# Router input by column blocks, expert sums by pair, and norms by token tile in a two-block transformer kernel

**Profiler page.** How to read it: one execution, slowest core, us unless ns; L and a number is a source line. 1 busy time by engine, 2 the same in 40 slices (tenths; PEclk the granted TensorE clock), 3 DMA queues, 4 the chain that set the end, 5 groups by cost and what they waited for, 6 DMA issues and landing times.

```text
span 1952.9 us, 29392 instructions
## 1 busy us (share of the span) xinstructions
PE 1650.3 (85%) x11444; PEld 1367.9 (70%) x11444; DVE 733.3 (38%) x1565; ACT 677.6 (35%) x1147; POOL 795.4 (41%) x332
## 2 busy tenths in 40 slices
PE   5977787878987697787999888798979888879896
PEld 5857543445967543443998888797869788879885
DVE  5355311003545411003584343413338734442243
ACT  2442111111443211111446543354433466335442
POOL 2412000002512000001784447687857645648784
PEclk9988799998988799998999989899989999989998
DMA  6214299995214199996442235344534423254450
GB/s 239 83 58 173 99 421 422 422 422 226 98 65 172 44 412 422 422 422 289 161 167 108 106 108 205 130 175 168 193 112 171 143 98 128 91 195 179 153 192 22
DMA packets 55904, 386.54 MB, mean 198 GB/s; under 512 B 6256, under 2 KB 7664, under 8 KB 10480
## 3 DMA queue, kind: packets, MB, share of 16 engines
q1 hardware_dynamic: 55792, 385.01, 51.0%
HBM read 383.94 MB, written 1.05 MB: 197 GB/s over the span
## 4 chain that ended last, share of the span: by engine, by line
PE 52%; DMA 16%; DVE 11%; PEld 7%; ACT 5%; issue 4%; DVEq 3%; POOL 1%; ACTq 1%; PEldq 0%; SPq 0%
DMA slabs<-in_w_up 15%; PE ps_a L479 7%; PE ps_a L480 7%; PE ps_a L481 7%; PE ps_a L837 5%; PE ps_v L479 4%; PE ps_v L480 4%; PE ps_v L481 4%; PE ps_o L593 2%; PEld ps_v L479 2%; PEld ps_v L481 2%; PEld ps_v L480 2%; DVE ps_o L1819 2%; PE ps_o L862 2%; PE ps_v L887 1%
## 5 line engine op out<-in xcount | busy, mean ns | idle before, releaser
L1963 POOL TENSOR_TENSOR w_lo<-slabs,w_hi 128x1024 fp32r<-128x1024 f32 x328 | 795.1, 2432 | 1134.5 <-ACT w_hi L1017 1133.3
L1017 ACT CAST w_hi<-slabs 128x1024 fp32r<-128x1024 f32 x328 | 341.1, 1045 | 374.7 <-PE ps_v L481 263.6
L479 PE MATMUL ps_a<-xT_hi,w_hi 128*128 128x256 f32 (+1 forms) x1360 | 391.6, 288 | 5.6 <-POOL w_lo L1963 5.6
L480 PE MATMUL ps_a<-xT_lo,w_hi 128*128 128x256 f32 (+1 forms) x1360 | 386.4, 284 | 0.0
L481 PE MATMUL ps_a<-xT_hi,w_lo 128*128 128x256 f32 (+1 forms) x1360 | 386.1, 284 | 0.0
L479 PE MATMUL ps_v<-w_hi,xT_hi 128*128 128x256 f32 (+2 forms) x768 | 255.2, 332 | 44.1 <-DVE xT_lo L1372 19.5
L479 PEld LDWEIGHTS ps_a<-xT_hi,w_hi 128*128 128x128 f32 (+1 forms) x1360 | 261.5, 192 | 10.1 <-POOL w_lo L1963 6.4
L480 PEld LDWEIGHTS ps_a<-xT_lo,w_hi 128*128 128x128 f32 (+1 forms) x1360 | 261.4, 192 | 1.5 <-issue 1.4
L481 PEld LDWEIGHTS ps_a<-xT_hi,w_lo 128*128 128x128 f32 (+1 forms) x1360 | 261.2, 192 | 0.0
L480 PE MATMUL ps_v<-w_lo,xT_hi 128*128 128x256 f32 (+2 forms) x768 | 252.6, 329 | 0.0
L481 PE MATMUL ps_v<-w_hi,xT_lo 128*128 128x256 f32 (+2 forms) x768 | 252.3, 328 | 0.0
(11 more groups left out here) (259 smaller groups left out, 2390.7 us busy)
## 6 DMA issues: line engine op xcount, KB each, us to landing
slabs<-in_weights SPq DMA_DIRECT2D x162, 1024.0 KB, 4.8
slabs<-in_w_down SPq DMA_DIRECT2D x40, 1024.0 KB, 25.6
slabs<-in_w_gate SPq DMA_DIRECT2D x32, 1024.0 KB, 20.7
r<-in_w_gate SPq DMA_DIRECT2D x32, 1024.0 KB, 22.9
r<-in_w_up SPq DMA_DIRECT2D x32, 1024.0 KB, 22.1
slabs<-in_w_up SPq DMA_DIRECT2D x24, 1024.0 KB, 23.3
r<-in_w_down SPq DMA_DIRECT2D x16, 1024.0 KB, 23.1
xs<-in_w_up SPq DMA_DIRECT2D x8, 1024.0 KB, 26.0
```

The source lines that it names most:

```text
L479: mm(o, w[0], y[0], start=start, stop=False, skip_group_check=True)
L480: mm(o, w[0], y[1], start=False, stop=False, skip_group_check=True)
L1017: nc.scalar.copy(w_hi[:, j % STAGES, 0:n].rearrange("p (k n) -> p k n", n=src.shape[2]), src).then_inc(hi_ready, 1)
L1963: nc.gpsimd.tensor_tensor(lo, src, hi.bitcast(F32), ALU.subtract).then_inc(lo_ready, 1)
```

**Old kernel.**

- median of three runs: 1956.09 us (1953.38 to 1957.79)
- the profiled execution's own time, and its span: 1954.71 us, 1952.9 us
- TensorE matmul busy: 1650.3 us (85%)
- VectorE, ScalarE, GpSimd busy: 733.3, 677.6, 795.4 us
- chain that ended last: TensorE 52%, DMA 16%, VectorE 11%

**Reference program.**

```python
# first block, twice
h = h + hybrid_mixer(rms_norm(h, attn_norm[l]), ...)             # ends in concat @ w_o
xt = rms_norm(h, ffn_norm[l])
group_w, group_id = top_k(softmax(xt @ w_group), 1)              # one of 8 groups
top_logits, local_id = top_k(in_group(xt @ w_router), 2)         # 2 of its 4 experts
y[token] += gate * ((silu(xb @ w_gate[e]) * (xb @ w_up[e])) @ w_down[e])
h = h + y
x = rms_norm(h, final_norm)
# second block, twice
m = gates[0] * y_a + gates[1] * y_b + gates[2] * y_c
x = layer_norm(ALPHA * x + m @ w_o[l], ln1_g[l], ln1_b[l])
f = square(relu(x @ w_ff1[l] + b_ff1[l]))
x = layer_norm(ALPHA * x + f @ w_ff2[l] + b_ff2[l], ln2_g[l], ln2_b[l])
```

**Modification.** Seven things, all in the order and size of pieces of work:

- the router's input is transposed block by block (256 columns each) inside the mixer's output product, and the logits are summed block by block; ScalarE alone copies it out;
- the normed x for the gathers is no longer stored: its high and low parts are made from x and the scale directly, the low part behind the choice of groups;
- the slot matrix is built ahead of the choice of experts; its transposes come before the gathers, the gates' small products before the last two gathers;
- `ys` holds one pair. Its product and the add to x run in the next pair's loop (for the first pair, on zeros), and only the last pair's run behind the loop;
- the gated branches' sum is split into high and low parts pair of blocks by pair of blocks, as it is made;
- the norms give out token tile by token tile: the transposes follow each tile, the last feed-forward slab ends tile by tile, and the output is stored in two transfers;
- the reciprocal square root uses one step of third order and one of second order in place of three of second order.

```diff
+            def turn_split_x():
+                banks = [bank_v() for _ in range(4)]
+                for t in range(TT):
+                    pe.wait_ge(xs_ready, n_xs.up())
+                    for b in range(4):
+                        for kk in range(2):
+                            k = 2 * b + kk
+                            last = nc.tensor.transpose(banks[b][:, kk * SEQ + t * P:kk * SEQ + (t + 1) * P],
+                                                       x[:, t, k * P:(k + 1) * P], ident)
+                        if t == TT - 1:
+                            last.then_inc(v_full, 1)
...
-                for _ in range(4):
-                    output_half(1)
+                def router_input(b):
+                    pe.wait_ge(xs_ready, n_xs.up())
+                    bank = bank_a()
+                    for kk in range(2):
+                        for t in range(TT):
+                            k = 2 * b + kk
+                            last = nc.tensor.transpose(bank[:, kk * SEQ + t * P:kk * SEQ + (t + 1) * P],
+                                                       x[:, t, k * P:(k + 1) * P], ident)
+                    last.then_inc(a_full, 1)
+                output_half(1)
+                output_half(1)
+                router_input(0)
+                output_half(1)
+                router_input(1)
+                output_half(1)
+                router_input(2)
+                logits = bank_v()
+                def router(b):
+                    pe.wait_ge(xT_act, n_xa.up())
+                    for k in range(2 * b, 2 * b + 2):
+                        for t in range(TT):
+                            last = mm(logits[:, t * 40:(t + 1) * 40], xTm[:, k, t * P:(t + 1) * P], routew[:, k, :],
+                                      start=(k == 0 and t == 0), stop=(k == KD - 1), skip_group_check=True)
+                    return last
+                router(0)
+                router_input(3)
+                router(1)
+                router(2)
+                router(3).then_inc(v_full, 1)
...
+                        def combine(t):
+                            for n in range(2):
+                                if t == 0:
+                                    pe.wait_ge(m["y_free"], c * 4 + 2)
+                                pe.wait_ge(m["comb_free"], c * 4 + 2 * t + n + 1)
+                                mm(ps_o[:, n, :], sgT_pair[:, t * P:(t + 1) * P], ys[:, 0, n * BANK:(n + 1) * BANK],
+                                   start=True, stop=True).then_inc(m["comb_full"], 1)
...
                         for j in range(PER_PAIR + 2):
                             if j < PER_PAIR:
                                 gate_up(j)
                             if 1 <= j <= PER_PAIR:
                                 turn_hidden(j - 1)
+                            if j < TT:
+                                combine(j)
                             if j >= 2:
                                 down(j - 2)
...
-                            for pair in range(PAIRS):
-                                last = mm(ps_v[:, i, :], sgT[:, pair, t * P:(t + 1) * P],
-                                          ys[:, pair, n * BANK:(n + 1) * BANK],
-                                          start=(pair == 0), stop=(pair == PAIRS - 1))
-                            last.then_inc(m["v_full"], 1)
+                            mm(ps_v[:, i, :], sgT_pair[:, t * P:(t + 1) * P], ys[:, 0, n * BANK:(n + 1) * BANK],
+                               start=True, stop=True).then_inc(m["v_full"], 1)
...
+                    if i == 15:
+                        w = [half_weights(1, D) for _ in range(2)]
+                        for t in range(TT):
+                            for k in range(2):
+                                for n in range(2):
+                                    last = mm3(banks[2 * t + n], both(xT, ALL, 2 * (i % 4) + k, slice(t * P, (t + 1) * P)),
+                                               both(w[k], ALL, 0, slice(n * BANK, (n + 1) * BANK)), False, k == 1)
+                                    if k:
+                                        last.then_inc(v_full, 1)
...
-                pe.drain().then_inc(v_full, 4)
...
# ScalarE and VectorE, mixture
-                    nc.scalar.copy(xn[0][:, t, :], xs[:, t, :]).then_inc(xT_hi, 1)
+                    f(xn[0][:, t, :], x[:, t, :], ACT.Copy, scale=rstd[:, t:t + 1]).then_inc(xT_hi, 1)
...
                 rms_scale(4)
-                turned(KD, lambda k: vec("ffn_norm", KD * l + k))
-                normed().then_inc(xn_ready, 1)
...
+                ve.sem_inc(xn_ready, 1)
...
                 ve.drain().then_inc(oh_ready, 1)
+                for t in range(TT):
+                    ve.wait_ge(xT_hi, n_hi.up())
+                    v_.scalar_tensor_tensor(xn[1][:, t, :], x[:, t, :], rstd[:, t:t + 1], xn[0][:, t, :].bitcast(F32),
+                                            ALU.mult, ALU.subtract).then_inc(xT_lo, 1)
...
+                slot_matrix()
...
+                            if j < TT:
+                                for n in range(2):
+                                    ve.wait_ge(m["comb_full"], c * 4 + 2 * j + n + 1)
+                                    xv = x[:, j, n * BANK:(n + 1) * BANK]
+                                    v_.tensor_tensor(xv, xv, ps_o[:, n, :], ALU.add)
+                                    ve.drain().then_inc(m["comb_free"], 1)
...
# VectorE, second mixer
+                        if branch == 2:
+                            ve.drain().then_inc(mT_ready, 1)
+                            if b:
+                                split_lo(mT[:, 2 * b - 2:2 * b, :], 2 * b - 2, 2)
...
-                for i in range(4):
-                    split_lo(mT[:, 2 * i:2 * i + 2, :], 2 * i, 2)
+                split_lo(mT[:, 6:8, :], 6, 2)
...
-                layer_norm(3, 4, 2)
+                    layer_norm(3, 4, 2, [t], xs_ready if l < DEPTH - 1 else x_final)
```

More of the change, by code:

```diff
@@ L449, in turn_split @@
                     split_pair[k0 // 2 + b] = n_lo.up()
+            def turn_split_x():
[9 more added lines that the diff above has]
+                            last.then_inc(v_full, 1)
+                for b in range(4):
+                    turn_banks.append((nv.n - 3 + b, banks[b]))
+                    split_pair[b] = n_lo.up()
             split_pair = {}
@@ L750, in mixer1 @@
                 turn_split(oc, KD // 2, KD // 2)
-                for _ in range(4):
-                    output_half(1)
+                def router_input(b):
[14 more added lines that the diff above has]
+                router_input(2)
+                pe.wait_ge(routew_in, 16 * (l + 1))
+                logits = bank_v()
[11 more added lines that the diff above has]
+                router(3).then_inc(v_full, 1)
+                logits_read.append((v_full, nv.n))
             def mixture(l):
                 m = moe[l]
[L756 to L764, removed]
                 pe.wait_ge(oh_ready, l + 1)
-                pe.wait_ge(xT_lo, n_lo.up(TT))
-                xs_split.append((xT_lo, n_lo.n))
                 bank = bank_v()
@@ L818, in mixture @@
                         last.then_inc(m["v_full"], 1)
+                    for k in range(KD):
+                        if k == KD - 2:
+                            bank = take_v()
+                            for g in range(GROUPS):
+                                for u in range(TT):
+                                    last = mm(bank[SLOTS:P, g * PER_GROUP:(g + 1) * PER_GROUP],
+                                              sg[:, u, g * SLOTS:(g + 1) * SLOTS], gl[:, u, :],
+                                              start=(u == 0), stop=(u == TT - 1))
+                            last.then_inc(m["v_full"], 1)
+                        bank = take_v() if k % 2 else take_a()
+                        for u in range(TT):
+                            for i in range(2):
+                                last = mm(bank, xn[i][:, u, k * P:(k + 1) * P], sg_r[:, u, :],
+                                          start=(u == 0 and i == 0), stop=(u == TT - 1 and i == 1))
+                        last.then_inc(m["v_full" if k % 2 else "a_full"], 1)
                     with pe.Fori(0, PAIRS) as p:
@@ L1049, in turned_hi @@
                     last.then_inc(xT_hi, 1)
[L1051 to L1064, removed]
             def attention(fill):
@@ L1153, in mixer1 @@
                 nslab.up(4)
+                for b in range(4):
+                    bank = two(bank_a())
+                    for kk in range(2):
+                        last = f(xTm[:, 2 * b + kk, :], bank[:, kk, :], ACT.Copy, scale=vec("ffn_norm", KD * l + 2 * b + kk))
+                    last.then_inc(xT_act, 1)
+                    act.drain().then_inc(a_free, 1)
             def mixture(l):
                 m = moe[l]
-                turned(KD, lambda k: vec("ffn_norm", KD * l + k))
                 act.wait_ge(xn_ready, l + 1)
                 for t in range(TT):
```

(102 more changed lines are left out.)

53 lines of the change are left out of this document (26 added, 27 removed).

**Outcome.** Change in run time: -0.96%.

| | before | after |
|---|---|---|
| median | 1954.74 us (1951.32 to 1957.79) | 1935.58 us (1934.46 to 1937.04) |
| span of the profiled execution | 1952.9 us | 1932.7 us |
| VectorE busy | 733.3 us | 759.0 us |
| TensorE matmul busy | 1650.3 us | 1655.1 us |

The medians are over four runs of each kernel. The ratio of after to before is 0.9904, with a 95% interval of 0.9893 to 0.9916: 19.2 us gained where 44 were forecast.

A forecast was written before the change was run, and what follows sets the result against it. Serial chains ahead of the experts, behind them and at the second mixer's norms were to shrink, with transfers bounding the experts' loop. 15 + 17 + 9 + 3 = 44 us, so 1912 us, range 1902 to 1928.

The forecast's parts named there:

- The loop of the experts ends a fixed time after its first buffers are given back: Experts' loop: transfers bound it at about 422 GB/s, so an earlier first gate product moves its end by as much.
- Ahead of the experts 7.5 us a layer: Last column sum to first gather: logits about 4 us behind the sum, gathers 7 us earlier; 15 us in all.
- A better clock gives 1 or 2 us back there: Ahead of the first buffer release: a better clock may return 1 or 2 us of the first combine's cost.
- Behind the experts 8.5 us a layer: Sums behind the experts' loop: one pair in place of four, about 7 us replacing 15.6; 17 us in all.
- The first combine ahead of the first release costs 1.75 us: Start of the experts' loop: the first combine stands ahead of the first buffer release and takes back 1.75 us.
- The gated branches save 1 us a layer: Second mixer's gated branches: the change saves 1 us, part of 9 us for both layers.
- The last slab by token tile and the norms tile by tile save 2 us a layer, the first norm 1.6: Second mixer: first token tile half a slab early, tiles turned as normed, 2 us; first norm 1.6; part of 9.
- Shorter roots and the split final norm give 3 us: Norms: shorter reciprocal roots and the final norm split by token tile give 3 us together.
- The strongest way to the other side: Experts' loop: combines delay buffer returns, losing 28 us; residuals starve TensorE another 20, ending at 1960; slower chance 0.03.

**Why the prediction was too large.**

The gain comes from the first block: with the whole second block, and the final norm, put back in their old order and only the shorter roots kept there, the change gains 25.2 us (1928.95 us). Of these the sums over pairs bring 6.8 (a run without them gained 12.4 in place of 19.2); most of the rest is the stretch ahead of the experts, which the traces show 7.5 us shorter in layer 0 and which no run takes back as a whole. The gain is small because the second block, which was to save 9 us, costs 6, and because the sums over pairs bring half of what was forecast. The cost in the second block has a run: with only the split of the gated branches' sum taken back the kernel took 1928.71 us, a gain of 25.5 in place of 19.2.

- **The loop of the experts ends a fixed time after its first buffers are given back.** Right. From the first release to the first sum over pairs 216.5 us passed before and 216.4 after, so what is won ahead of the loop stays won.
- **Ahead of the experts 7.5 us a layer, by the logits coming earlier and the gathers still waiting for the end of VectorE's chain.** Right in size and in what ends the wait. The logits were read 4.3 us behind the last column sum in place of 12.8, and the first gate product came 31.6 us behind it in place of 39.1. Layer 0 as a whole, with the combine, started its sums over pairs 7.1 us earlier, layer 1 another 7.7. With the banks given to TensorE ahead of the choice of experts, its first work stood 5.3 us earlier, the first gate product 3.6 and the first combine 2.1. The placing of the router's transposes between the column blocks carries little: with them behind all four blocks the kernel took 1936.85 us, a gain of 17.3 us that cannot be told from 19.2, and in layer 0's trace TensorE's first work came 1.7 us later.
- **A better clock gives 1 or 2 us back there.** Named rightly, and a little more. From the first gate product to the first release 9.5 us passed in place of 10.2, with a combine of 1.9 us added: 2.6 us came back, in layer 0 at a granted clock of 1.00 in place of 0.72. It is no sure gain: in layer 0 of the kernel with the banks given early that clock was 0.70 up to the first combine, and 1.5 us were lost.
- **Behind the experts 8.5 us a layer, VectorE's add and square at 1.5 us a bank setting the pace.** The pace was named right and mis-sized. Four banks took 9.2 us in place of 6, and the stretch shrank by 5.9 us in layer 0, of which the shorter root is a part, and by 4.8 in layer 1; against the sums put back behind the loop, with the shorter root in both, it was 5.2 in layer 0. The missed step: with most of TensorE's 14 us gone, the squares of x fall on GpSimd's subtraction of the next weights and take up to 2.20 us in place of 0.69. Before, one such stall of the squares (1.92 us) lay hidden behind TensorE. With GpSimd held back at three norms, all four squares took 0.69 us and the kernel 1926.74 us, a gain of 27.4.
- **The first combine ahead of the first release costs 1.75 us.** Right: it took 1.91 us. With all sums over pairs back behind the loop the kernel gained 12.4 us, so they bring 6.8 us net where 13.5 were forecast.
- **The gated branches save 1 us a layer.** Wrong in sign, and the largest miss of the second block. VectorE, splitting block by block, waited 5.93 us for a copy that ScalarE had queued behind a weight rounding, which itself waited for TensorE. The split costs 1.9 us a layer up to the sum behind it; taken back alone, it makes the kernel 1928.71 us, the rest of the 6.3 us won coming from a granted clock that was better in the feed-forward.
- **The last slab by token tile and the norms tile by tile save 2 us a layer, the first norm 1.6.** Not realised: with these put back as well as the branches' split, the gain was 25.2 us against 25.5, so together they are worth nothing that can be told. The first norm did save: the feed-forward's first product started 13.2 us behind the last sum ahead of it in place of 15.1. At the end of the feed-forward VectorE did begin 3 us ahead of the last product's start. But the new order needs both halves of the last slab before it can start, so TensorE stood 1.0 us; both halves are also given back only at its end, so GpSimd's next two subtractions (4.6 us from 1399.14) fell on the norm, where two operations on 128x1 numbers took 2.32 and 2.22 us in place of 0.16. From the first layer's first sum behind the branches to the next layer's first product 2.0 us were lost, 1.2 of them gone again with the branches' split taken back; with GpSimd held back in the norms the same stretch took 235.3 us, 2.3 less than before. So in this stretch the forecast's saving was there, and the collision with GpSimd ate it.
- **Shorter roots and the split final norm give 3 us.** Not settled. From the load of the final norm's row to the second block's first product 1.1 us were won; a root saves two operations of 0.24 us each, and nine norms have one, but no run took the shorter root back.
- **The strongest way to the other side, combines that hold up the return of buffers.** It did not happen, as the 216.4 us show.

Up to the second block 32 us were forecast, 35 with the roots and the final norm, and 26.5 measured in the trace; the second block was forecast at 9 and measured at -6.3. So 15 of the 25 us missed lie in the second block.

The rule behind the stalls stands in the Trainium skill, page "SBUF — State Buffer", section "Who interferes with whom": a VectorE instruction with two inputs in SBUF contends with a GpSimd instruction that reads SBUF, and the one that issues second waits for the whole of the other. The trace agrees: the longest stalled operations, 2.20 to 2.42 us, come close to one subtraction of GpSimd, about 2.4, while adds with an operand in PSUM kept their 0.69 us in the same stretch. So a forecast of this change had to ask which engine becomes busy in the time that it frees.

**What to carry to other kernels.**

When a change removes the work that hid a stretch, list what the other engines start at the same trigger: here the next weights' subtraction had been harmless under 14 us of matmuls and then took 3 us of the stretch that got shorter. A piece handed over early helps only if the engine that must take it up has nothing in its in-order queue that waits for the giver's own reader; follow the queue, not the data. And see whether a finer order gives buffers back later than the coarse one did.

**What the runs showed of the hardware.**

- An operation of VectorE on 128x1 numbers took 2.32 us in place of 0.16 while GpSimd subtracted 128x1024 tiles, and 0.16 again with GpSimd still: small operations are held for as long as large ones.
- The granted clock in the same products behind the same norm was 0.50 and then 0.81 in one kernel, and 0.75 and then 1.00 in another that reached it 2.4 us earlier; the difference goes with about 1 us a layer. The experts' first products up to the first combine took 3.6 us at 1.00 in one kernel and 5.1 us at 0.70 in another. No run here shows what decides it.
